# A trunk kernel on one core: SSD's sample states are only read in the mixer, and the state updates are spread over three FFNs

## The diff under test

In the mixer a half sample is only read: the decay, the update and the store are gone, `C.h` is taken of the old state, and `SSDOut` applies the decay and adds `dt * x * (B.C)`. The sums `B.C` come from one small matmul. B, dt * x and the decays are kept in three small tiles. SSD's 16 half samples are loaded again, decayed, updated and stored in FFN2 of layer 0; retention's 32 updates move to FFN1 and FFN2 of layer 1, 16 in each. The updates use six buffers with loads three ahead, and the rows of B or v are turned 512 columns at a time.

```diff
@@ SSDSample, in the mixer
-                        e.wait_ge(hb_out[(u - 1) % 4], 16 * ((u - 1) // 4 + 1))
                         e.wait_ge(hy_done, 8 * u)
                         S.load(e, u + 3)
-                def act(S, e):
...
-                    for j in range(8):
-                        v = hb[:, u % 4, j, :]
-                        jj = 8 * (u % 2) + j
-                        ins = nc.scalar.activation(v, v, ACT.Copy, scale=dtE[:, jj, NS + b:NS + b + 1])
-                    ins.then_inc(dec_done, 1)
...
-                    spread72(e, psum[:, 5 - u % 2, :].rearrange("p (q n) -> p q n", q=2), u // 2, BC[:, :, c:c + 256]).then_inc(bcb_done, 1)
+                    spread72(e, psum[:, 5 - u % 2, 0:256], u // 2, BC[:, c:c + 256]).then_inc(bcb_done, 1)
...
-                    for j in range(8):
-                        v, n = hb[:, u % 4, j, :], (j // 4) * P
-                        ins = e.scalar_tensor_tensor(out=v, in0=psum[:, 5 - u % 2, n:n + P], scalar=xdt[:, 8 * (u % 2) + j, b:b + 1],
-                                                     in1=v, op0=ALU.mult, op1=ALU.add)
-                    ins.then_inc(h_new, 1)
@@ SSDOut
+                    e.memset(keep_b[:, 0:64], 0.0)
+                    e.tensor_copy(keep_b[:, 64:96].rearrange("p (g b) -> p g b", g=4), bcol[:, :, :])
+                    e.tensor_copy(keep_d[:, :, :], deck[:, :, :])
+                    link(e, "dve", e.tensor_copy(keep_x[:, :, :], xdt[:, :, :]))
+                    w = xdt.rearrange("p (g j) b -> p g j b", g=4)
+                    link(e, "dve", e.tensor_tensor(ysm[:, :, :], ysm[:, :, :], deck[:, :, :], ALU.mult))
+                    link(e, "dve", e.tensor_tensor(w, w, bcs[:, :, :].unsqueeze(2).to_broadcast([P, 4, 4, NS]), ALU.mult))
+                    link(e, "dve", e.tensor_tensor(ysm[:, :, :], ysm[:, :, :], xdt[:, :, :], ALU.add))
@@ the updates
+            class SSDUpdate(Stage):
...
+                def pool(S, e):
+                    if S.n + AHEAD < 16:
+                        e.wait_ge(bcb_done, 2 * NS + S.n + 1)
+                        S.job.load(e, S.n + AHEAD)
...
+                def act(S, e):
+                    n = S.n
+                    if n >= 1:
+                        S.keep(e, n - 1)
+                    S.job.landed(e, n)
+                    for j in range(8):
+                        v = S.job.bufs[n % LB][:, j * P:(j + 1) * P]
+                        ins = nc.scalar.activation(v, v, ACT.Copy, scale=keep_d[:, 8 * (n % 2) + j, n // 2:n // 2 + 1])
+                    ins.then_inc(dec_done, 1)
+
+                def dve(S, e):
+                    n = S.n
+                    e.wait_ge(dec_done, n + 1)
+                    e.wait_ge(bcb_done, 2 * NS + n + 1)
+                    for j in range(8):
+                        v, c = S.job.bufs[n % LB][:, j * P:(j + 1) * P], (j // 4) * P
+                        ins = e.scalar_tensor_tensor(out=v, in0=psum[:, 6 + n % 2, c:c + P], scalar=keep_x[:, 8 * (n % 2) + j, n // 2:n // 2 + 1],
+                                                     in1=v, op0=ALU.mult, op1=ALU.add)
+                    ins.then_inc(h_new, 1)
@@ where they stand (chunks of the FFN's input matrix, chunks of its output matrix)
-                spots = list(range(1, 22, 2)), list(range(1, 16, 3))
+                return placed(rows, LaterStart(job, free), [SSDUpdate(job, n) for n in range(16)], SSDStored(job, 15), range(2, 22, 2), (0, 2, 4, 6, 8, 10))
...
+                return placed(rows, LaterStart(job, free), [RetUpdate(job, n, 16 * q + n, banks) for n in range(16)], RetStored(job, 15, 16 * q + 15, banks),
+                              range(2, 22, 2) if q == 0 else [*range(2, 22, 2), 21], (0, 2, 4, 6, 8, 10) if q == 0 else (1, 3, 5, 7, 9))
```

More of the change, by code:

```diff
@@ L318, in pool @@
                     S.epool(S, e)
+                    if S.cpu == 2:
+                        return
                 for l in range(S.n):
@@ L429, in add @@
                     e.tensor_tensor(acc[:, at, :], acc[:, at, :], sq[:, at, :], ALU.add).then_inc(acc_done, 1)
-                walk(e, S.n, add)
+                walk(e, S.n, add, first=max([0] + [l + 1 for l in S.hooks]) if cpu == 2 else 0)
             return Linear(W, n, kt, tiles, parts, rhs, ready=ready, act=act, dve=dve, cpu=cpu, pool=pool, hooks=hooks, straight=True, kwise=kwise, kready=kready)
@@ L869, in ffn @@
             residual(w_out, 2 * KD, KF // 2, 1, by_rows(w_out, KF // 2), (Hh, Hl), 0.5, gcol,
-                     ready=at_least(h_ready, f0 + KF // 2 + 2), cpu=2, hooks={0: [HReady()] + side[1].get(0, []), **{c: w for c, w in side[1].items() if c}, **turns}, by_token=True, final=final)
+                     ready=at_least(h_ready, f0 + KF // 2 + 2), cpu=2, hooks={c: ([HReady()] if c == 0 else []) + side[1].get(c, []) + turns.get(c, []) for c in {0, *side[1], *turns}}, by_token=True, final=final)
         G_FFN1, G_MIX, G_X, G_MEM, G_FFN2, G_FIN, G_SSD, G_M = 0, 16, 32, 48, 64, 80, 88, 104
@@ L913, in build @@
         ret_moves = [16 * len([i for i in range(NS * RH) if s_buf(i) == k]) for k in range(SB)]
-        LB = 8
+        LB, AHEAD = 6, 3
+        KEEP = REG + 80128
+        LATE = [16 * len([n for n in range(16) if n % LB == k]) for k in range(LB)]
         steps_over = []
@@ L1433, in mixer_ab @@
             k_tm = place("k_tm", [P, 2, 1024], at=R0 + 16 * T * 4)
-            BC = place("BC", [72, 2, 512], F32R, at=norm_at)
+            BC = place("BC", [72, 512], F32R, at=norm_at)
+            deck = place("deck", [P, 16, NS], at=norm_at + 3200)
+            bcp = place("bcp", [P, 4, NS], at=norm_at + 3712)
+            bcs = place("bcs", [P, 4, NS], at=norm_at + 3840)
+            bcol = place("bcol", [P, 4, NS], at=R2 + 39424)
+            keep_x = place("keep_x", [P, 16, NS], at=KEEP)
+            keep_d = place("keep_d", [P, 16, NS], at=KEEP + 512)
+            keep_b = place("keep_b", [P, 64 + 32], at=KEEP + 1024)
             jk = place("jk", [P, 4, P], at=norm_at + 4096)
@@ L1476, in dve, with pe @@
                     e.tensor_tensor(qks[:, :, :], qf[:, :, NP:T], kf[:, :, NP:T], ALU.mult).then_inc(qk_made, 1)
+            class SampleSums(Stage):
+                def pe(S, e):
+                    e.wait_ge(qk_made, 1)
+                    e.matmul(psum[:, 4, 0:32], ones[:, :], bcp[:, :, :].rearrange("p g b -> p (g b)"), start=True, stop=True).then_inc(qk_sum, 1)
+            class SampleSumsOut(Stage):
+                def dve(S, e):
+                    e.wait_ge(qk_sum, 1)
+                    e.tensor_copy(bcs[:, :, :], psum[:, 4, 0:32].rearrange("p (g b) -> p g b", g=4)).then_inc(qk_made, 1)
             class SSDSample(Stage):
@@ L1549, in pe @@
                 def pe(S, e): pass
-                def act(S, e):
-                    S.keep(e, 2 * NS - 2)
-                    S.keep(e, 2 * NS - 1)
                 def dve(S, e):
-                    S.update(e, 2 * NS - 1)
+                    S.read(e, 2 * NS - 1)
             rs_done = sem_of("ret_scores")
@@ L1632, in act @@
                     e.dma_start(O[8][0, 0, i // 2, (i % 2) * P:(i % 2 + 1) * P, :], rst[:, i % 2, :]).then_inc(rS_stored[i % 2], 16)
-            sb = place("sb", [P, SB, 2, 512], at=R2 + 16896)
+            sb = [place(f"sb{i}", [P, 2, 512], at=R0 + 16 * T * 4 + 4096 if i == 1 else R2 + 16896 + 4096 * i) for i in range(SB)]
             buf = s_buf
@@ L1722, in mixer_ab @@
             keep_k = place("keep_k", [P, 8, NS], at=norm_at + 2 * T * 4 + 768)
[L1723 to L1727, removed]
+            ring = s_in + hb_in[0:1], s_out + hb_out[0:1]
+            late_decayed, late_spread, late_updated = conv_u, conv_own, conv_seq
+            B_late = place("B_late", [72, 512], F32R, at=REG + 49152)
+            v_late = [place("v_late0", [72, 1024], F32R, at=REG + 51200), place("v_late1", [72, 1024], F32R, at=REG + 67232)]
+            late_bufs = [[place(f"late{q}_{k}", [P, 1024], at=at + 4096 * k) for k in range(LB)] for q, at in enumerate((REG + 55296, REG + 71328))]
             class RetKeep(Stage):
@@ L1735, in dve, with __init__ @@
                     link(e, "dve", e.tensor_copy(keep_k[:, :, :], ks[:, :, :]))
-            class LateRows(Rows72):
-                def __init__(S, ready):
-                    S.dst, S.n, S.bank0, S.ready = v_late, 4, 6, ready
+            class LateRow(Rows72):
+                def __init__(S, src, dst, bank, ready=None):
+                    S.src, S.dst, S.bank0, S.ready, S.n = src, dst, bank, ready, 1
                     S.r0 = tot["rows"]
-                    tot["rows"] += S.n
+                    tot["rows"] += 1
@@ L1756, in load_late @@
[L1756 to L1763, removed]
+                    if S.ready:
+                        S.ready(e)
+                    for q in range(4):
+                        e.transpose(psum[0:72, S.bank0, q * P:(q + 1) * P], S.src[:, 8 * q:8 * q + 72], ident[:, :])
```

(135 more changed lines are left out.)

92 lines of the change are left out of this document (31 added, 61 removed).

## What the kernel has to compute

```python
# SSD, a sample's single token: 32 heads of a 64 x 128 state, in 4 groups
h = h * exp(dt * a) + dt * x * B^T        # output ssm_s
y = h @ C
# retention, a sample's single token: 4 heads of a 256 x 512 state
S = S * gamma_h + k * v^T                 # output ret_s
o = q @ S
# FFN
x = x + 0.5 * (silu(n @ W_gate) * (n @ W_up)) @ W_out
```

## Baseline

| what | us |
|---|---|
| median of the timed runs | 1871.67 |
| the profiled execution, its own time | 1873.32 |
| its span | 1871.5 |
| TensorE / VectorE / ScalarE busy in the span | 1729.1 / 1257.0 / 849.2 |
| first FFN of layer 0 (no updates in it), 26 to 204: TensorE busy | 176.81 of 178 |
| mixer's z matmul, 488 to 502: TensorE / VectorE busy | 13.09 / 12.31 of 14 |
| the same, 515 to 529 | 12.46 / 12.31 of 14 |
| the same and what follows it, 559 to 579 | 16.54 / 19.41 of 20 |
| FFN2 of layer 0, 924 to 1128 | 197.69 / 144.61 of 204 |
| FFN1 of layer 1, 1160 to 1330 | 169.25 / 124.51 of 170 |
| FFN2 of layer 1 (no updates in it), 1690 to 1730 | 40.00 / 28.36 of 40 |
| eight decays of a half sample in the chain of work that ended last | 2.45 |
| eight updates of a half sample in that chain | 2.08 |
| VectorE's accumulator reads behind the products, 448 to 579 | 10.6 |
| a split of ScalarE, its remainder on VectorE, in the chain | 1.81, 2.29 |

### Its profile

The page is one execution under the profiler, slowest core; times in us unless marked ns, Lnnn a source line. Parts: engine busy times, 40 slices in busy tenths (PEclk is TensorE's granted clock), DMA queues, the critical chain, the costliest instruction groups (busy, mean ns, idle before and its releaser), DMA issues.

```text
span 1871.5 us, 34186 instructions
## 1 busy us (share of the span) xinstructions
PE 1729.1 (92%) x13592; PEld 1631.0 (87%) x13592; DVE 1257.0 (67%) x2249; ACT 849.2 (45%) x1156; POOL 233.8 (12%) x337
## 2 busy tenths in 40 slices
PE   7999988998978799998989999999998789999998
PEld 7999988987757679887889999999887688799998
DVE  5765677786887664586667766876656769567653
ACT  5433456365666533333344444544544633343333
POOL 1001100200011021211300011001311032020011
PEclk9999989999999898999999999999989999999999
DMA  8665735444787485658578879887834477746653
GB/s 226 183 167 170 219 116 170 122 128 135 216 271 242 146 276 178 223 202 294 181 235 270 244 228 280 270 257 215 271 101 139 151 248 276 262 137 180 179 155 116
DMA packets 468211, 378.08 MB, mean 202 GB/s; under 512 B 15145, under 2 KB 436293, under 8 KB 468037
## 3 DMA queue, kind: packets, MB, share of 16 engines
q1 hardware_dynamic: 409904, 254.87, 46.8%
q0 software_dynamic: 24896, 88.72, 13.5%
q10 hardware_dynamic: 33280, 32.65, 5.1%
HBM read 337.73 MB, written 38.66 MB: 201 GB/s over the span
## 4 chain that ended last, share of the span: by engine, by line
PE 64%; DVE 14%; ACT 12%; issue 5%; DMA 4%; ACTq 0%; POOL 0%; SPq 0%; DVEq 0%; POOLq 0%
PE psum L264 18%; PE psum L265 17%; PE psum L266 17%; ACT whi L212 5%; DVE wlo L218 4%; DVE kc L2194 1%; DMA raw<-in_w_ffn_in 1%; ACT hb L1508 1%; PE psum L592 1%; PE psum L2270 1%; PE psum L481 1%; PE psum L2365 1%; DMA mtok<-in_mem_prompt 1%; PE psum L827 1%; PE psum L1717 1%
## 5 line engine op out<-in xcount | busy, mean ns | idle before, releaser
L218 DVE TENSOR_TENSOR wlo<-raw,whi 128x2048 fp32r<-128x2048 f32 (+2 forms) x261 | 553.3, 2121 | 270.0 <-ACT whi L212 269.4
L264 PE MATMUL psum<-xnh,whi 128*128 128x264 f32 x2328 | 675.2, 290 | 8.6 <-DVE ht L1174 4.3
L265 PE MATMUL psum<-xnl,whi 128*128 128x264 f32 x2328 | 666.5, 286 | 0.0
L266 PE MATMUL psum<-xnh,wlo 128*128 128x264 f32 x2328 | 665.2, 286 | 0.0
L212 ACT ACTIVATE whi<-raw 128x2048 fp32r<-128x2048 f32 (+2 forms) x261 | 460.9, 1767 | 132.1 <-DMA raw<-in_w_ffn_out 51.2
L264 PEld LDWEIGHTS psum<-xnh,whi 128*128 128x128 f32 x2328 | 446.0, 192 | 20.4 <-issue 17.4
L265 PEld LDWEIGHTS psum<-xnl,whi 128*128 128x128 f32 x2328 | 445.9, 192 | 2.0
L266 PEld LDWEIGHTS psum<-xnh,wlo 128*128 128x128 f32 x2328 | 443.3, 190 | 0.0
L264 PE MATMUL psum<-Hh,whi 128*128 128x264 f32 x704 | 200.8, 285 | 0.0
L266 PE MATMUL psum<-Hh,wlo 128*128 128x264 f32 x704 | 199.9, 284 | 0.0
L265 PE MATMUL psum<-Hl,whi 128*128 128x264 f32 x704 | 199.2, 283 | 0.0
(11 more groups left out here) (567 smaller groups left out, 2890.9 us busy)
## 6 DMA issues: line engine op xcount, KB each, us to landing
raw<-in_w_ffn_in SPq DMA_DIRECT2D x176, 512.0 KB, 5.1
raw<-in_w_in_ab SPq DMA_DIRECT2D x88, 512.0 KB, 4.6
raw<-in_w_ffn_out SPq DMA_DIRECT2D x64, 384.0 KB, 4.0
raw<-in_w_ffn_out SPq DMA_DIRECT2D x64, 320.0 KB, 3.4
sb<-in_state_ret POOLq DMA_DIRECT2D x32, 512.0 KB, 5.0
raw<-in_w_out_ab SPq DMA_DIRECT2D x32, 512.0 KB, 5.0
kc<-in_cache_mem_k POOLq DMA_DIRECT2D x32, 512.0 KB, 7.1
raw<-in_w_xkv SPq DMA_DIRECT2D x32, 512.0 KB, 4.6
```

The source lines that it names most:

```text
L218: nc.vector.tensor_tensor(wlo[:, c % SLOTS, 0:m], raw[:, c % SLOTS, 0:m], whi[:, c % SLOTS, 0:m].bitcast(F32), ALU.subtract).then_inc(lo_d ...
L264: e.matmul(out, a, hi[:, kk, 0:S.cols], start=first, stop=False)
L265: e.matmul(out, a, lo[:, kk, 0:S.cols], start=False, stop=False)
L266: m = e.matmul(out, b, hi[:, kk, 0:S.cols], start=False, stop=final)
```

## Expected

TensorE was taken to bound the feed-forward blocks, VectorE the mixer's z chunks. Mixer -19, FFN2 of layer 0 +2, FFN1 of layer 1 +3, last FFN +7: -7 us, 1864 us, 8 times in 10 between 1849 and 1878.

## On the chip

Change in run time: -1.0%.

The kernel after takes 1851.95 us (median of 4 runs, 1850.89 to 1855.77) against 1871.62 us before: a ratio of 0.990, 95% interval 0.9882 to 0.9917, or 19.7 us less. The profiled execution after took 1851.53 us, its span is 1849.6 us.

What follows compares the result with a forecast made beforehand.

Steps and rivals of the forecast that it cites:

- VectorE bounds the z chunks: Mixer's eight z chunks: VectorE, busy 12.31 of 14 us between 515 and 529 us, sets the pace.
- The mixer gains 19 us: Mixer: six chunks win about 14 us, the tail about 6, fewer rows 1, new small operations give back 2.
- Turning fewer rows at the start of FFN2 wins 11 us: Second FFN of layer 0, chunk 0: 32 transposes and their 4.9 us wait shrink to 8, about 11 us gained.
- The series of SiLU, eight decays and eight updates loses 13 us in FFN2: FFN2 of layer 0: a pair goes from 11.08 to about 12.8 us; ten lose 17, less some 4 absorbed.
- FFN1 of layer 1 loses 3 us to its rows: FFN1 of layer 1: retention's rows are now turned there, some 3.4 us; a loss of 3 us.
- The last FFN loses 7 us: Last FFN: retention's rows (some 3.4 us), 16 spreads (3.4 us) and a new VectorE-ScalarE ring lose 7 us.
- The other way: Strongest rival: hand-overs keep the mixer tied, gaining only 8 us, and FFN2's ring loses its full 17: 1879 us.

## Afterwards

### Why the prediction was wrong: the main gain was placed on the wrong engine, and one loss was priced against too low a base

The forecast was 1864 us (1849 to 1878), 7 us faster; measured were 1851.95 us, 19.7 us faster. The direction and the range held, but the kernel won nearly three times what was forecast.

The main cause of the outcome: in the mixer's eight z chunks, ScalarE's decays of the sample states stood in a ring that runs through three engines. One turn is: ScalarE splits a chunk, VectorE makes the remainder and scales the gate, ScalarE takes the SiLU and copies, TensorE makes retention's products, ScalarE copies their result, does eight decays, and splits the next chunk. The ring took 13.5 us a chunk, 2.45 of them decays, while TensorE needs 11.7. With the decays alone put back into the new kernel the step went from 11.7 to 12.97 us and the kernel took 1869.48 us, 16 of the 19.7 us lost again. With VectorE's updates put back as well the step stayed at 12.97 us, and the kernel took 1874.71 us, the whole gain lost. With the stores of the states put back alone it took 1858.65 us, some 4 us more than the new kernel and within the noise.

**Point by point:**

- *VectorE bounds the z chunks, since it is busy 12.31 of 14 us.* This step failed. With VectorE's updates alone put back, VectorE was busy 13.86 of 14 us and TensorE still lost nothing: 11.78 us a chunk. The updates cost 10 us, but mostly as a backlog behind the last z chunks. A share of 88% was taken for the bound; ScalarE, busy 8.89 of 14 us, was passed over, though the chain of work of before had its decays in every turn.
- *The mixer gains 19 us (14 in the chunks, 6 behind, 1 for rows, less 2).* The size was near: 20.2 us at the split behind the z chunks (15.6 over six chunks, 4.2 behind them, 0.4 ahead), 21.5 at the FFN. That is no support for VectorE as the bound. It was near because the time the chunks fall to was taken from TensorE, whichever engine had held them: 11 us were forecast, 11.7 measured in the middle and 9.5 to 10.8 in three others. That the old pace went away in full was luck, since the change took both the decays and the updates out of the mixer.
- *Turning fewer rows at the start of FFN2 wins 11 us.* 9.3 were measured. With the rows alone spread out in the old kernel only 4 us came: behind the eight loads issued at once, a chunk of weights was then 4.82 us late. So it seems that the 9.3 needed the loads three ahead too, which were not seen as a gain; no run changed the loads alone.
- *The series of SiLU, eight decays and eight updates loses 13 us in FFN2.* The mechanism was right, the term mis-sized: 6.8 us. The pair came to 12.72 us where 12.8 was forecast, but the forecast compared it with one pair of 11.08 us. Over chunks 8 to 20 a pair had taken 11.65 us before, TensorE's own pace (11.6 in the first FFN, which has no updates), and takes 12.52 after: 0.87 us a pair lost, not 1.7, or 8.7 us in ten pairs, not 17. With the decays of these updates left out the pair took 11.46 us.
- *FFN1 of layer 1 loses 3 us to its rows.* It came out even. Before, a chunk of weights was 2.22 us late and chunk 1 to chunk 2 took 8.41 us; after, it takes 5.00. The 3.4 us won there were lost again by chunk 20 (3.1), about what was forecast for the rows; no run separates the rows from the rest.
- *The last FFN loses 7 us.* 5.9 were measured.
- *The other way: the mixer stays tied by its hand-overs between TensorE and the other engines and gains only 8 us.* The hand-overs do form a ring, but without its 2.45 us of decays a turn of 12.97 us comes to 10.5, under TensorE's own 11.7, so it no longer binds.
- Not forecast: 3.4 us won between FFN1 of layer 1 and the last FFN, in a mixer and a cross attention that the change leaves alone. In the cross attention ScalarE's wait for a chunk of weights went from 1.44 to 0.49 us, and TensorE's for the memory's tokens from 3.66 to 2.25. In the other six kernels that were run, the stretch from the last input chunk of that FFN to the first of the last FFN came out 0.3 to 5.5 us shorter than before (3.5 in the new kernel, 1.7 in the old one with its rows spread), so it looks like transfer timing. No run tests it; this stays open.

Summed by the trace: 0.4 us ahead of the first FFN, 21.5 won up to FFN2 of layer 0, 2.8 from there to FFN1 of layer 1, 3.1 from there to the last FFN, less 5.9 in the last FFN: 21.9 of span, and 19.7 in the timed medians. Of the 15 us between the forecast's 7 and the span's 21.9, 6 are the size of the series in FFN2, 3 the late weights that went away in FFN1 of layer 1, 3 the unchanged stretch, 2.5 the mixer, and the rest is small.

### What to carry to other kernels

When the chain of work changes engine at every step, no busy share names the bound: follow one turn of it, add its pieces, and compare the sum without the piece to be removed with what the next engine needs alone. Price a new delay against the average pace of the stretch, over many chunks, and not against one turn in a timeline. When a pause is taken away, look at which transfers it had been hiding, and limit how many loads go out ahead.

### What the runs showed of the hardware

- Eight ScalarE instructions of 128x128, each shown as 389 ns long, pass in 2.45 us in a row, 0.31 us each. These 2.45 us, in front of a split of 1.81, are what held the other engines in the ring.
- An engine busy 13.86 of 14 us (VectorE) cost TensorE nothing in the middle of the stage, while one busy 9 of 13 us (ScalarE, decays back) cost it 1.3 us a chunk.
- At 336, 344 and 352 GB/s the DMA share stood at 1.07, 1.04 and 1.04. Behind eight loads of 512 KB, weights that are split two chunks ahead of their use came 4.82 us late, behind six 2.22.
- Issuing a store of 512 KB took 0.24 to 0.75 us of a chain through ScalarE in which the decays of the same data took 2.45.
